# A decoder layer on one core: routing and experts in one block, rows gathered two experts ahead, hidden rows stored before their gain, no clearing between blocks

## The diff under test

- Between the projection and the mixer nothing is cleared: GpSimd clears the spent semaphores at the start of its part of the mixer block. The last z panel is stored by SyncE; the stores are waited for by the SyncE that loads them again, and the block doesn't wait for them.
- Routing and experts are one block. The expert programs follow the routing on each engine.
- The normalised rows are stored to DRAM without gain and bias, two tiles ahead of expert 0's first gate and up chunk and two ahead of its second. The first embedding weights follow. The first gather uses `slot_token` itself and waits only for these rows and the table. Gain and bias are put in as `xg` is turned to `xT`: the first half by two VectorE operations, the second by eight ScalarE operations of 128x64.
- Tiles 2 and 3 are turned back to `h` after the table.
- In the expert loop TensorE turns the next expert's rows right behind the gate and up product, and VectorE then copies the token numbers of the expert after that.
- `xg` is cleared by GpSimd in the mixer block. The last scatters are waited for by SyncE in the last block.

```diff
 # run_projection: sync, scalar, gpsimd
+                for t in range(TT):
+                    sp.wait_ge(acc_taken, ACC_FREE + 4 * LAST + t + 1)
+                    sp.dma_start(scr.zT[SSD_W - PW + t * P:SSD_W - PW + (t + 1) * P, :], stage[:, t, :]).then_inc(z_last, 16)
                 sp.wait_ge(rows_stored, 16)
...
-                act.wait_ge(conv_stored, 16 * (1 + CONV_PANELS))
...
-                for n in range(ZX_PANELS - CONV_PANELS):
+                for n in range(ZX_PANELS - CONV_PANELS - 1):
                     store(ZX[0] + CONV_PANELS + n, lambda t: scr.zT[n * PW + t * P:n * PW + (t + 1) * P, :])
-                for t in range(TT):
-                    pool.wait_ge(stored[t], 16 * (LAST + 1 - CONV_PANELS))
 # run_mix: sync
+                sp.wait_ge(keep.xbc_stored, keep.xbc_stores)
                 sp.dma_start(xbc[:, XT:CT, :], src[:, 0:bc, :]).then_inc(xbc_here[0], 16)
...
+                for t in range(TT):
+                    sp.wait_ge(keep.z_stored[t], keep.z_stores)
+                sp.wait_ge(keep.z_last, 16 * TT)
                 sp.dma_start(z[:], scr.zT.rearrange("(i p) n -> p i n", p=P)).then_inc(z_here, 16)
...
-                for j in range(GU_CHUNKS):
-                    gate_and_up(j)
-                for t in range(TT):
-                    sp.wait_ge(back_out, (t + 1) * (DK // 4))
-                    sp.dma_start(scr.h1[t * P:(t + 1) * P, :], h[:, t, :]).then_inc(h_stored, 16)
-                sp.wait_ge(h_stored, 16 * TT)
+                def rows_out(t):
+                    sp.wait_ge(normed, t + 1)
+                    sp.dma_start(scr.h1[t * P:(t + 1) * P, :], h[:, t, :]).then_inc(h_stored[t], 16)
+
+                rows_out(0)
+                rows_out(1)
+                gate_and_up(0)
+                rows_out(2)
+                rows_out(3)
+                gate_and_up(1)
...
+                experts_sync(sp)
 # run_mix: tensor, behind the logits
-                for t in range(TT - 1):
+                for t in range(TT // 2):
                     turn_back(t)
...
-                turn_back(TT - 1)
                 pe.wait_ge(placed, 1)
-                pe.wait_ge(back_out, UNITS_H)
+                pe.wait_ge(back_out, UNITS_H // 2)
...
+                pe.wait_ge(tokens_ready, 1)
+                for t in range(TT // 2, TT):
+                    turn_back(t)
+                experts_tensor(pe)
 # run_mix: gpsimd
+                for s in keep.spent:
+                    pool.sem_clear(s)
...
+                for t in range(TT):
+                    pool.wait_ge(h_stored[t], 16)
+                pool.wait_ge(tokens_ready, 1)
+                pool.indirect_dma_start(out=keep.xg[:], out_offset=None, in_=scr.h1.rearrange("t (h c) -> (t h) c", h=2),
+                                        in_offset=bass.IndirectOffsetOnAxis(ap=keep.slot_token[:, 0:1], axis=0),
+                                        bounds_check=2 * SEQ - 1, oob_is_err=False).then_inc(keep.x_here, 16)
+                experts_gpsimd(pool)
 # experts
-        def x_from_psum(act, half, done):
-            own = xT[:].rearrange("p (h j k) n -> p j h k n", h=2, j=2)[:, half]
-            act.activation(own, turn[half][:, :].rearrange("p (k h n) -> p h k n", h=2, n=CAP), ACT.Copy).then_inc(done, 1)
+    def x_by_vector(dve, done, count):
+        own, source, gains = x_parts(0)
+        every = (P, 2, KG // 2, CAP)
+        dve.tensor_tensor(own, source, gains[0].unsqueeze(3).broadcast_to(every), ALU.mult).then_inc(x_scaled, 1)
+        dve.wait_ge(x_scaled, count)
+        dve.tensor_tensor(own, own, gains[1].unsqueeze(3).broadcast_to(every), ALU.add).then_inc(done, 1)
+
+    def x_by_scalar(act, done):
+        own, source, gains = x_parts(1)
+        for h in range(2):
+            for kk in range(KG // 2):
+                last = act.activation(own[:, h, kk], source[:, h, kk], ACT.Identity, bias=gains[1][:, h, kk:kk + 1],
+                                      scale=gains[0][:, h, kk:kk + 1])
+        last.then_inc(done, 1)
 # experts: tensor, the loop, for expert e
                     hidden(pe, j).then_inc(gu_used, 1)
+                pe.wait_ge(x_here, 16 * (e + 2))
+                turn_x(pe, x_turned, free=e + 1)
                 pe.wait_ge(hid_out, 1 + e + 1)
                 pe.wait_ge(act_ready, e + 1)
                 turn_hidden(pe).then_inc(hid_turned, 1)
                 embedding(n, i)
-                        pe.wait_ge(x_here, 16 * (e + 2))
-                        turn_x(pe, x_turned, free=2 * e + 1)
 # experts: scalar
                 act.activation(both_sb[:], hid[:], ACT.Copy).then_inc(hid_out, 1)
+                act.wait_ge(x_turned, 2 * (e + 1) + 2)
+                x_by_scalar(act, x_out[1])
                 act.wait_ge(hid_turned, e + 1)
...
-                for i in range(2):
-                    act.wait_ge(y_stored[i], STORED * (N_EXP // 2))
 # experts: vector
-                        dve.wait_ge(x_turned, 2 * (e + 1))
-                        token_copy(dve, e + 1, token_ready)
+                dve.wait_ge(x_turned, 2 * (e + 1) + 2)
+                token_copy(dve, e + 2, token_ready)
+                x_by_vector(dve, x_out[0], e + 2)
 # run_result: sync
+                for stored, count in keep.y_stored:
+                    sp.wait_ge(stored, count)
 # decoder_layer
-            clear_semaphores()
...
-                clear_semaphores()
```

More of the change, by code:

```diff
@@ L174, in run_projection @@
         rows_out, rows_stored = sem("rows_out"), sem("rows_stored")
[L176 removed]
+        passed = sem("passed")
         pass_weights = sem("pass_weights")
@@ L179, in run_projection @@
         skip_here, skip_spread = sem("skip_here"), sem("skip_spread")
-        taps_ready, conv_step, silu_done, conv_stored, passed_act = \
-            (sem(n) for n in ("taps_ready", "conv_step", "silu_done", "conv_stored", "passed_act"))
+        taps_ready, conv_step, silu_done, conv_stored = \
+            (sem(n) for n in ("taps_ready", "conv_step", "silu_done", "conv_stored"))
         dve_step = sem("dve_step")
@@ L212, in conv_count @@
             return 2 * CONV_TAPS * (t // 2 + 1) - 1 + t % 2
+        z_last = sem("z_last")
+        keep.z_stored, keep.z_stores, keep.z_last = stored, 16 * (LAST - CONV_PANELS), z_last
+        keep.xbc_stored, keep.xbc_stores = conv_stored, 16 * (1 + CONV_PANELS)
+        keep.pool_loads = [iq_here, heads_here]
         with nc.Block() as block:
@@ L769, in _ @@
                     pool.wait_ge(dots_ready, DOTS * (i + 1))
-                    pool.sem_inc(passed_pool, 1)
+                    pool.sem_inc(passed, 1)
                     load_iq(i + 1)
@@ L874, in run_mix @@
             sem("mv_ready"), sem("var_ready"), sem("root_ready"), sem("rstd_ready"), sem("shift_ready")
-        normed, h_stored = sem("onormed"), sem("h_stored")
+        normed, h_stored = sem("onormed"), [sem(f"h_stored{t}") for t in range(TT)]
         rw = sb("router_sb", [P, DK, N_EXP])
@@ L938, in cut @@
             return slice(c * P, (c + 1) * P)
+        for s in keep.spent:
+            nc.release_semaphore(s)
+        keep.back_out, keep.routed = back_out, sem("routed")
+        experts_sync, experts_tensor, experts_scalar, experts_vector, experts_gpsimd = \
+            expert_programs(k, w_gate, w_up, w_down, ple_w, ple_gate_w, scr, keep)
         with nc.Block() as block:
@@ L962, in _ @@
                     sp.dma_start(turned_rows[n * DK:(n + 1) * DK, :], v[0].rearrange("(k c) -> k c", c=P)).then_inc(p_here, 16)
-                sp.dma_start(p_in[:], p[0, 0].rearrange("(t p) n -> p t n", p=P)).then_inc(p_here, 16)
+                    sp.dma_start(keep.x_gain[:, n], v[0].rearrange("(h p k) -> p h k", h=2, k=KG)).then_inc(p_here, 16)
                 sp.dma_start(rw[:], router_w.rearrange("(k p) n -> p k n", p=P)).then_inc(rw_here, 16)
                 sp.dma_start(rb_row[:], router_b.rearrange("(a n) -> a n", a=1)).then_inc(rw_here, 16)
-                for n in range(HALF + CH, OUT_CHUNKS):
+                for n in range(HALF + CH, HALF + CH + 2):
+                    chunk(n)
+                sp.wait_ge(x_added, TT)
+                sp.dma_start(p_in[:], p[0, 0].rearrange("(t p) n -> p t n", p=P)).then_inc(p_here, 16)
+                for n in range(HALF + CH + 2, OUT_CHUNKS):
                     chunk(n)
@@ L978, in _ @@
                 sp.wait_ge(acc_ready, 2 * TT * OUT_PANELS)
-                for j in range(GU_CHUNKS):
-                    gate_and_up(j)
-                for t in range(TT):
-                    sp.wait_ge(back_out, (t + 1) * (DK // 4))
-                    sp.dma_start(scr.h1[t * P:(t + 1) * P, :], h[:, t, :]).then_inc(h_stored, 16)
-                sp.wait_ge(h_stored, 16 * TT)
+                def rows_out(t):
[7 more added lines that the diff above has]
+                gate_and_up(1)
+                pg = keep.gain[:].rearrange("p a n -> p (a n)").rearrange("p (k n) -> p k n", n=UW)
```

(88 more changed lines are left out.)

554 lines of the change are left out of this document (307 added, 247 removed).

## The computation

```python
mix = hybrid_mixer(h, ...)          # w_in projection, SSD scan, sparse attention, w_out projection
h   = layer_norm(ALPHA * h + mix, ln1_g, ln1_b)
ffn = grouped_moe(h, ...)           # 32 experts, top 2 in the best group, gates normalised
#   per expert: (silu(x @ w_gate) * (x @ w_up)) @ w_down on blocks of gathered rows
ple = sigmoid(h @ ple_gate_w) * (p @ ple_w)
h   = layer_norm(ALPHA * h + ffn + ple, ln2_g, ln2_b)
```

## Baseline

| | us or share |
|---|---|
| time, median of 3 | 2067.31 |
| time of the profiled execution | 2066.77 |
| its span | 2065.3 |
| TensorE busy | 1907.4 (92%) |
| VectorE busy | 581.4 (28%) |
| ScalarE busy | 470.8 (23%) |
| all DMA queues, moved | 568.55 MB, 275 GB/s over the span |
| granted TensorE clock, mean | 0.97 of full speed |

### Its profile

The page is one execution under the profiler, slowest core; times in us unless marked ns, Lnnn a source line. Parts: engine busy times, 40 slices in busy tenths (PEclk is TensorE's granted clock), DMA queues, the critical chain, the costliest instruction groups (busy, mean ns, idle before and its releaser), DMA issues. The chain is left out here.

```text
span 2065.3 us, 23448 instructions
## 1 busy us (share of the span) xinstructions
PE 1907.4 (92%) x9103; PEld 1221.3 (59%) x9103; DVE 581.4 (28%) x1073; ACT 470.8 (23%) x770; POOL 109.0 (5%) x149
## 2 busy tenths in 40 slices
PE   7999999999999799996999998999989999999982
PEld 6777777877788677774545444454444544444440
DVE  3223335864565274754000000000000000000007
ACT  3223332223333454233111010110101101011013
POOL 0000000000000000000000000000000000000000
PEclk9999999999999999997999999999999999999995
DMA  6333333432333442536899999999999999999955
GB/s 240 102 113 112 112 112 105 149 106 88 132 132 122 176 141 72 179 116 265 366 418 417 428 417 428 427 419 427 418 427 428 417 427 418 426 428 416 427 213 244
DMA packets 113327, 568.55 MB, mean 275 GB/s; under 512 B 17876, under 2 KB 36992, under 8 KB 85632
## 3 DMA queue, kind: packets, MB, share of 16 engines
q1 hardware_dynamic: 95602, 524.91, 63.3%
q0 software_dynamic: 14864, 35.68, 4.7%
q10 hardware_dynamic: 2816, 7.37, 1.0%
HBM read 546.38 MB, written 38.83 MB: 283 GB/s over the span
## 5 line engine op out<-in xcount | busy, mean ns | idle before, releaser
L1539 PE MATMUL mbank<-gu,xT 128*64 128x512 f32 x2048 | 455.7, 602 | 32.3 <-DMA gu<-in_w_up 31.6
L1539 PEld LDWEIGHTS mbank<-gu,xT 128*64 128x64 f32 x2048 | 150.7, 139 | 332.6 <-issue 306.5
L312 PE MATMUL bank<-xhi,whi 128*128 128x512 f32 x704 | 283.6, 403 | 6.4 <-issue 5.3
L312 PE MATMUL bank<-xlo,whi 128*128 128x512 f32 x704 | 276.1, 392 | 0.0
L312 PE MATMUL bank<-xhi,wlo 128*128 128x512 f32 x704 | 275.7, 392 | 0.0
L1554 PE MATMUL mbank<-dn,hid_sb 128*64 128x512 f32 x1024 | 226.8, 595 | 0.0
L1653 PE MATMUL mbank<-gain,hT 128*128 128x256 f32 x1024 | 226.3, 379 | 0.0
L1653 PEld LDWEIGHTS mbank<-gain,hT 128*128 128x128 f32 x1024 | 192.4, 190 | 24.8
L567 DVE TENSOR_TENSOR wlo<-raw,whi 128x2048 fp32r<-128x2048 f32 x53 | 121.4, 2292 | 178.2 <-ACT whi L424 178.0
L1777 DVE TENSOR_TENSOR act_sig<-mbank,act_sig 128x256 f32<-128x256 f32 x32 | 13.6, 425 | 556.8 <-ACT act_sig L1731 556.8
L312 PEld LDWEIGHTS bank<-xhi,whi 128*128 128x128 f32 x704 | 133.1, 189 | 46.0 <-issue 19.8
(11 more groups left out here) (316 smaller groups left out, 1938.1 us busy)
## 6 DMA issues: line engine op xcount, KB each, us to landing
dn<-in_w_down SPq DMA_DIRECT2D x64, 2048.0 KB, 15.5
gu<-in_w_gate SPq DMA_DIRECT2D x64, 2048.0 KB, 17.8
gu<-in_w_up SPq DMA_DIRECT2D x64, 2048.0 KB, 22.3
raw<-in_w_in SPq DMA_DIRECT2D x52, 1024.0 KB, 5.0
raw<-in_w_out SPq DMA_DIRECT2D x16, 1024.0 KB, 5.2
gain<-in_ple_gate_w SPq DMA_DIRECT2D x8, 2048.0 KB, 16.6
fy<-scratch_yt SPq DMA_DIRECT2D x8, 1024.0 KB, 11.6
scratch_qkT<-stage POOLq DMA_DIRECT2D x16, 256.0 KB, 3.9
```

The costliest lines, as they stand in the source:

```text
L312: last = pe.matmul(acc[t][:], b[:, kk, cut], a[:, kt, :], start=first, stop=final)
L1539: last = pe.matmul(hid[side * CAP:(side + 1) * CAP, :], xT[:, kt, :], gu[j][:, side, kk, :], start=(kt == 0), stop=(kt == DK - 1))
```

## Measured

Change in run time: -0.87%.

The changed kernel takes 2048.39 us (median of 4 runs, 2047.76 to 2051.53) beside 2067.22 us for the kernel before (4 runs), a ratio of 0.9913 with a 95% interval of 0.9896 to 0.993. The profiled execution has a span of 2046.7 us, against 2065.3 us. TensorE is busy for 1910.0 us (1907.4 before), VectorE for 622.7 us and ScalarE for 513.2 us; the queues moved 568.57 MB.

The account below looks back on a forecast made before the run. The prediction took DMA as the expert loop's limit and the boundaries as idle time of TensorE and DMA queues that shortens nearly in full: 1.7 + 8.5 + 4.5 + 5.8 = 20.5 us saved, about 2046.5 us, range 2037 to 2055 us.

Parts of the forecast that it names:

- Expert loop: Loop over 32 experts: DMA-limited, so only the last expert's 0.7 us and about 1 us of DMA gaps are saved.
- First boundary: Projection to mixer: without landing and clearing TensorE starts 7.5 us earlier, plus about 1 us from the clock; 8.5 us.
- The mixer behind is bound by TensorE and moves up as a whole: Mixer after the projection: TensorE sets its pace, so the whole 7.5 us earlier start is kept.
- Second boundary: Routing to experts: first gather goes 6 us earlier, ScalarE operations and late turned tiles cost about 1.5 us; 4.5 us net.
- Third boundary: Last scatter to last block: with only landing left, loads start 5 us earlier, plus 0.8 us from the gain's broadcast; 5.8 us.
- an earlier broadcast of the gain: In the last block: the broadcast of the gain starts earlier and saves 0.8 us more.

## Afterwards

### Why the prediction was right in its total and wrong in its terms

The prediction was 2046.5 us, 20.5 us saved, and 2048.39 us was measured, 18.8 us saved. (2067.31 less 20.5 would be 2046.8 us.) The main cause is as forecast: three block boundaries were shortened, which makes 15.1 us of the 18.6 us by which the profiled span fell (6.3, 7.0 and 1.8 us). TensorE's idle time at the first went from 9.64 to 1.53 us, and its 14.1 us of waiting for the first gathered rows went altogether. The total came out near partly by luck, since one term was too small and two too large.

- Expert loop: right in kind. It was said that DMA limits the loop (share 1.01 at 423 GB/s), so that hiding 22.3 us of TensorE's waits would bring about 1 us. The loop got 1.7 us shorter (up to 2.8 in other traces with the same loop), and TensorE's waits for weights rose from 31.6 to 44.6 us. With the order alone put back the kernel took 2053.02 us, 4.6 us more, and its loop 3.6 to 4.7 us more: the order is worth about a fifth of the waits that it hides. That the loop gained less than this against the kernel before may come from the new conversions with gain and bias, which were not tried apart. The rate stands near the 435 GB/s that the Trainium skill, "DMA: Bandwidth & Descriptors", section "Where 436 GB/s comes from", gives as the ceiling of the memory fabric. The same section says that the HBM side binds such loads at about 358 GB/s; here 423 GB/s were held over 960 us on one core, and the measurement decides.
- First boundary: 8.5 us forecast, 6.3 us measured, and the reason given was wrong in part. "Without landing and clearing I expect a start near 695, 7.5 us earlier": the start came 8.1 us earlier against the projection's end, but landing and clearing were the smaller part. With both put back, and SyncE storing the panel, the kernel took 2049.60 us and TensorE stood 4.15 us instead of 1.53. With GpSimd storing the last z panel and nothing cleared it took 2052.14 us and TensorE stood 6.73 us. With both, in the kernel before, it had been 9.64 us. So 5.2 of the 8.1 us came from the engine that stores, which the prediction did not name.
- "The mixer behind is bound by TensorE and moves up as a whole" failed. The first scan step needs its inputs `xbc`, whose load starts with the block and lands 12 us into it (11.7 to 12.2 in all eight kernels). TensorE started with its clock up and reached that step sooner, so it waited 3.6 us instead of 1.2 and then ran its next 4 us at a granted clock of 0.57 where it had run at 1.00. Of a lead of 11.3 us (24 products into the mixer, started at 693.17 us and at the full clock instead of at 702.34 us and half of it) 7.3 us were left behind that step. (1.1 us of both are the projection's.) From the step's first product to the turning of the third 128-row tile, near the end of the mixer, it took 208.9 us in the three kernels that had waited 0.8 to 1.5 us for `xbc`, and 210.5 to 210.7 us in the five that had waited 3.2 to 3.6 us.
- Second boundary: 4.5 us forecast, 7.0 us measured. The early gather is right: it left 11.6 us earlier by the clock, 4.2 us of it beyond the lead that the mixer's third tile already had. It followed the table 5.6 us sooner (about 6 had been forecast). The costs were larger than the 1.5 us set down: the table came 1.4 us later, counted from the third tile's turning, and the conversions of the first rows took 1.3 us more. Two gains were missed. One is the clock. The two tiles turned back behind the table were booked as a cost, but TensorE began them at a granted clock of 0.50 and was at 1.00 before they ended, so that the first gate and up chunk ran at 1.00 where it had 0.77, and took 7.3 us where it had taken 9.4. The other is the flight of the gather, 3.7 us where it had been 6.6, with a DMA share of 0.40 in place of 1.04. TensorE used the rows 2.0 us sooner after the issue. With the rows stored behind the turning back and no tile turned behind the table, the kernel took 2054.94 us, that chunk 10.0 us and the gather's flight 6.5 us. That run put several things back at once, so it does not tell these gains apart.
- Third boundary: 5.8 us forecast, 1.8 us measured. This is the step that failed most: "With only the landing left, the loads start near 2011.5". The landing was not what was left. The last scatter had landed 3.5 us after its issue, but the block was over only 5.63 us after the issue's end, and the last block's first load came then. Taking away the count and the branch behind the scatter changed nothing (2048.52 us, 5.62 us), though the data landed 2.6 us after the issue there; putting wait and clearing back cost 1.7 us (2050.05 us). The 0.8 us set down for an earlier broadcast of the gain did not come: from the last block's first load to the end it takes 48.9 us before and 48.8 us after.

The gaps at the first and third boundary are alike: where GpSimd has just issued a DMA, the block ends 4.9 us (store) or 5.6 to 6.0 us (scatter, six traces) behind the end of that issue, though nothing waits for the data. At the first boundary this is shown by exchange: with SyncE storing, 5.2 us of gap were gone. At the third, where the scatter stayed on GpSimd in every run, it is what remains with the count and the branch ruled out and the data landed 3 us earlier; that GpSimd is the cause was not shown there. What GpSimd does in that time no trace shows, and it stays open. Nor was it tried to hold the load of z back behind `xbc`, which would tell how much of the 4 us lost at the scan's first step is due to their sharing the queues.

### What to carry to other kernels

Ask of each block boundary which engine issued the last DMA, before counting waits and clearing: a store that SyncE can do should not be GpSimd's last act in a block. When a boundary is shortened, look for the first load that starts with the new block and has to be there some microseconds in, as it turns into the next wait. In a loop whose DMA share is 1, a better order on TensorE brings a fraction of the waits that it hides. Look at what else is under way when a gather is issued that others wait for, and at the clock that TensorE comes out of a wait with: work that fills the wait can pay by it.

### What was not expected of the hardware

- A block in which GpSimd had just issued a DMA ended 4.9 us (store of 128x512) and 5.6 to 6.0 us (scatter) behind the end of the issue. The Trainium skill, "Perfetto Trace Analysis", section "DMA Instruction — SWDGE (GPSIMD)", says that the instruction's end in the profile marks the end of descriptor making and not of the data's way. The trace agrees: the scatter's record is 0.99 us long and its data landed 3.5 us after issue. The block went on for 3 us more.
- Waiting for landed stores, clearing all semaphores and a second barrier cost 2.6 us of gap at the first boundary with SyncE storing, 2.9 us with GpSimd storing, and 1.6 us at the third.
- The clock behind an idle stretch: after 1.53 us of idle the mixer's products ran at the full clock (1.00 over 4 us), after 4.15, 6.73 and 9.64 us at half of it (0.50). Waits of 0.8 to 1.5 us for `xbc` were followed by 1.00 over 4 us, waits of 3.2 to 3.6 us by 0.57 to 0.63.
